# Activation products with an operand in PSUM, one clock-keeping matmul among the logits, and the norm's factor in the selection matrix

## The diff under test

- The clamped up values and their product with the gate stay in `bank[1]`; the last product of the activation reads them from there and writes `act` in SBUF.
- `h2` keeps the rows before the norm's factor and the shift. The factor `stat[:, 22 + t]` now stands in `S_j`, and the shift `sh2x` is added as the gathered rows are copied out of `bank[3]`. `h2_rows` goes away, and what waited for it waits for `xw_turn_ready`.
- Of the four `keep_warm` products one stands ahead of the second `logits`; each has 512 columns and other operands.

```diff
@@ -175,7 +175,8 @@
         rstd1 = gB[:, 4096:4608]
         sqout = gB[:, 4096:5120]
         sqp = gB[:, 4608:5120]
-        g1b, sh2b, w2b = (gB[:, 1024 * i:1024 * (i + 1)] for i in range(3))
+        g1b, w2b = (gB[:, 1024 * i:1024 * (i + 1)] for i in (0, 2))
+        sh2x = gB[:, 4608:5120]
         down_bias = gB[:, 4096:4608]
 
         ld = pB[:, 0:2048].rearrange("p (n t) -> p n t", n=4)
@@ -275,7 +276,7 @@
         mod2_used rows2_ready rows2_out rows2_in w2_ready g2_in half_used
         eac_ready xw_ready rb_done xs_free mixg_filled mixg_read arg_ready segexp_ready segm_ready ydiag_done
         silu_ready gla_sq gst gsq yz_ready ssd_sq sst ssq mix_ready
-        op_done op_read xnew_ready nsq nst xw_turn_ready h2_ready log_done logc_done crow_ready wr_in ex_ready ex_done sel_made rank_done
+        op_done op_read xnew_ready nsq nst xw_turn_ready log_done logc_done crow_ready wr_in ex_ready ex_done sel_made rank_done
         last_jobs job_tables slots_ready s_ready gather_done xrow_ready xT_done xg_ready sel_ready sel_used gm_ready up_read sig_ready
         act_ready actT_done actT_ready sg_ready sgt_done sgt_ready y_ready scat_done moe_used moe_done
         fsq fst out_ready stored dve act pool""".split()
@@ -414,7 +415,7 @@
                     expert_unit(i, GU[e], DN[e])
 
             staged_unit(0, 1, GU[1], DN[1], staged_1[0])
-            sp.wait_ge(S["h2_ready"], 4)
+            sp.wait_ge(S["xw_turn_ready"], 4)
             staged_unit(1, 2, GU[1], DN[1], staged_1[1])
             sp.wait_ge(S["last_jobs"], 1)
             direct_units(1, 2)
@@ -529,7 +530,7 @@
             pool.wait_ge(S["kvmul_ready"], 4)
             pool.wait_ge(S["o_done"], 2)
             rows2 = mod2_rows.rearrange("r g c -> (r g c)")
-            for i, dst in enumerate((g1b, sh2b, w2b)):
+            for i, dst in ((0, g1b), (2, w2b)):
                 pool.dma_start(dst, rows2[1024 * i:1024 * (i + 1)].partition_broadcast(P)).then_inc(S["rows2_in"], 16)
             pool.dma_start(sh2col, rows2[1024:2048].rearrange("(p k) -> p k", p=P)).then_inc(S["wr_in"], 16)
             pool.dma_start(wr, A["w_router"].rearrange("(k p) e -> p k e", p=P)).then_inc(S["wr_in"], 16)
@@ -545,6 +546,8 @@
                                ).then_inc(S["down_in"], 16)
             pool.wait_ge(S["w2_ready"], 1)
             for half in range(2):
+                pool.dma_start(sh2x[64 * half:64 * half + 64, :], rows2[1024 + 512 * half:1536 + 512 * half].partition_broadcast(64)
+                               ).then_inc(S["g2_in"], 16)
                 pool.dma_start(g2x[64 * half:64 * half + 64, :], rows2[3072 + 512 * half:3584 + 512 * half].partition_broadcast(64)
                                ).then_inc(S["g2_in"], 16)
             pool.wait_ge(S["op_done"], 8)
@@ -1205,6 +1208,11 @@
             last.then_inc(S["logc_done"], 1)
             pe.wait_ge(S["misc_read"], M_MIXT[1] + 1)
 
+            def keep_warm(n):
+
+                for _ in range(n):
+                    mm(bank[3], ones, x_tm[:, 0, 0:512], start=True, stop=True)
+
             def xw_turn(t, half):
                 b = misc_begin(M_H2T + 2 * t + half)
                 pe.wait_ge(S["xw_turn_ready"], 2 * t + half + 1)
@@ -1231,12 +1239,8 @@
             mm(bank[6][:, 96:96 + NE], ones[0:1, :], crow, start=True, stop=True)
             logits(0)
             xw_turn(1, 1)
+            keep_warm(1)
             logits(1)
-
-            def keep_warm(n):
-
-                for _ in range(n):
-                    mm(bank[3][:, 0:SPAN], ones, mask[0], start=True, stop=True)
 
             def gate_up_bias(j, start=True):
 
@@ -1248,7 +1252,7 @@
                 last.then_inc(S["sel_used"], 1)
 
 
-            keep_warm(4)
+            keep_warm(3)
 
             b = bank[6]
             pe.wait_ge(S["sel_made"], 1)
@@ -1269,7 +1273,7 @@
                               h2[:, t, 512 * half:512 * half + 512], start=(t == 0), stop=(t == 1))
                 return last
 
-            pe.wait_ge(S["h2_ready"], 4)
+            pe.wait_ge(S["xw_turn_ready"], 4)
 
             def gather_first(j):
                 pe.wait_ge(S["s_ready"], j + 1)
@@ -1720,7 +1724,7 @@
                         step(last)
                 last.then_inc(S["mix_ready"], 1)
             v.wait_ge(S["late_in"], 48)
-            v.wait_ge(S["rows2_in"], 48)
+            v.wait_ge(S["rows2_in"], 32)
             TT(w2b, w2b, n2row, ALU.mult).then_inc(S["w2_ready"], 1)
             v.wait_ge(S["w2_ready"], 1)
             v.wait_ge(S["logc_done"], 1)
@@ -1750,27 +1754,18 @@
                 step.settle()
                 V.reciprocal(st, st).then_inc(S["nst"], 1)
 
-            def h2_rows(t):
-                v.wait_ge(S["nsq"], 3 * t + 3)
-                for half in range(2):
-                    c = slice(512 * half, 512 * half + 512)
-                    v.wait_ge(S["misc_filled"], M_H2T + 2 * t + half + 1)
-                    STT(out=h2[:, t, c], in0=h2[:, t, c], scalar=stat[:, 22 + t:23 + t], in1=sh2b[:, c], op0=ALU.mult,
-                        op1=ALU.add).then_inc(S["h2_ready"], 1)
-
             x_new(0, 0)
             x_new(0, 1)
             x_stats(0)
             x_new(1, 0)
-            h2_rows(0)
             x_new(1, 1)
             x_stats(1)
-            h2_rows(1)
 
             TS(job_sel, part_no[0:PARTS * NE, :], 0.0, None, ALU.is_equal).then_inc(S["sel_ready"], 1)
 
             for t in range(2):
                 v.wait_ge(S["log_done"], t + 1)
+                v.wait_ge(S["nsq"], 3 * t + 3)
                 if t == 0:
                     step(V.tensor_copy(logc, bank[6][:, 96:96 + NE]))
                     step.settle()
@@ -1824,7 +1819,7 @@
             def select_tokens(slots, own):
 
                 for t in range(2):
-                    last = TS(S_j[:, t, :], slots, own[:, t, :], None, ALU.is_equal)
+                    last = TS(S_j[:, t, :], slots, own[:, t, :], stat[:, 22 + t:23 + t], ALU.is_equal, ALU.mult)
                 last.then_inc(S["s_ready"], 1)
 
             def select_gates(slots2, own, gate):
@@ -1839,7 +1834,7 @@
 
             def xrow_copy(j):
                 v.wait_ge(S["gather_done"], j + 1)
-                V.tensor_copy(xrow, bank[3]).then_inc(S["xrow_ready"], 1)
+                TT(xrow, bank[3], sh2x, ALU.add).then_inc(S["xrow_ready"], 1)
 
             def xg_copy(j):
                 v.wait_ge(S["xT_done"], j + 1)
@@ -1854,13 +1849,13 @@
 
                 v.wait_ge(S["moe_used"], NPAIR * j + GPAIR)
                 TS(gm, bank[0], LIMIT, None, ALU.min).then_inc(S["gm_ready"], 1)
-                TS(act, bank[1], LIMIT, -LIMIT, ALU.min, ALU.max).then_inc(S["up_read"], 1)
+                TS(bank[1], bank[1], LIMIT, -LIMIT, ALU.min, ALU.max).then_inc(S["up_read"], 1)
                 v.wait_ge(S["up_read"], 2 * j + 1)
                 v.wait_ge(S["gm_ready"], j + 1)
-                STT(out=act, in0=act, scalar=1.0, in1=gm, op0=ALU.add, op1=ALU.mult).then_inc(S["up_read"], 1)
+                STT(out=bank[1], in0=bank[1], scalar=1.0, in1=gm, op0=ALU.add, op1=ALU.mult).then_inc(S["up_read"], 1)
                 v.wait_ge(S["up_read"], 2 * j + 2)
                 v.wait_ge(S["sig_ready"], j + 1)
-                TT(act, act, sig, ALU.mult).then_inc(S["act_ready"], 1)
+                TT(act, bank[1], sig, ALU.mult).then_inc(S["act_ready"], 1)
                 v.wait_ge(S["sgt_done"], j + 1)
                 v.wait_ge(S["scat_done"], j + 1)
                 V.tensor_copy(SGT, bank[2][:, 0:256].rearrange("p (t c) -> p t c", t=2)).then_inc(S["sgt_ready"], 1)
@@ -1881,6 +1876,7 @@
             select_gates(slot_no, RT[:, :, 0:1], GT[:, :, 0:1])
             v.wait_ge(S["ranks_read"], 1)
             last_jobs(nc, S, step, cnt[:, 2, :], cnt[:, 0, :], cnt[:, 1, :], ints[:, 2 * (NJ + 1):], ones)
+            v.wait_ge(S["g2_in"], 64)
             xrow_copy(0)
             xg_copy(0)
             v.wait_ge(S["gates_T"], 1)
@@ -1891,7 +1887,6 @@
                     step(last)
             last.then_inc(S["gates_T_read"], 1)
             v.wait_ge(S["down_in"], 32)
-            v.wait_ge(S["g2_in"], 32)
             for half in range(2):
                 rows = slice(64 * half, 64 * half + NE)
                 TT(down_bias[rows, :], down_bias[rows, :], g2x[rows, :], ALU.mult).then_inc(S["down_scaled"], 1)
```

## What the kernel has to compute

```python
h2 = rmsnorm(x, norm2) * (1.0 + sc2) + sh2                      # (256, 1024)
logits = h2 @ w_router + b_router                               # 32 experts
top_val, top_idx = lax.top_k(logits, 4); gates = softmax(top_val)
# for the tokens of each expert e:
gu = h2[toks] @ w_gate_up[e] + b_gate_up[e]
gate, up = gu[:, :1024], gu[:, 1024:]
gate = minimum(gate, 7.0); up = clip(up, -7.0, 7.0)
y = ((up + 1.0) * gate * sigmoid(1.702 * gate)) @ w_down[e] + b_down[e]
out[toks] += y * gates
x = rmsnorm(x + g2 * out, final_norm)
```

## The kernel as it stood

| what | us |
|---|---|
| median of 3 runs (lowest, highest) | 1271.48 (1270.86, 1273.11) |
| the profiled execution's own time | 1273.56 |
| its span in the profile | 1271.8 |
| TensorE matmuls busy | 1210.0 (95%) |
| GpSimd busy | 770.9 (61%) |
| VectorE busy | 481.7 (38%) |
| ScalarE busy | 152.8 (12%) |
| mean DMA rate over the span | 357 GB/s |
| mean granted clock of TensorE | 0.985 of full speed |

### Its profile

One profiled execution on the slowest core, in us unless ns is written; L12 is line 12 of the kernel. 1 busy time (PEld: TensorE's weight loads), 2 busy tenths in 40 slices (PEclk: granted clock), 3 DMA queues, 4 the chain that ended last, 5 costly groups with the idle time before them and its releaser, 6 DMA issues.

```text
span 1271.8 us, 16521 instructions
## 1 busy us (share of the span) xinstructions
PE 1210.0 (95%) x5844; PEld 508.8 (40%) x5845; DVE 481.7 (38%) x852; ACT 152.8 (12%) x266; POOL 770.9 (61%) x787
## 2 busy tenths in 40 slices
PE   4999999899999999999999999999999999999997
PEld 2434788765333333333333333333333333333332
DVE  4177321737433433323443332233322323343323
ACT  3131211542001000000000000010000000100001
POOL 4000320101268868888888888888886888888830
PEclk8989999998999999999999999999999999999999
DMA  9588522437799989999999999999999899999992
GB/s 320 228 331 349 212 73 78 146 109 271 284 428 429 427 330 424 429 426 429 428 428 429 428 429 429 429 428 428 429 429 429 342 426 429 429 429 428 429 428 95
DMA packets 43400, 454.58 MB, mean 357 GB/s; under 512 B 5880, under 2 KB 7992, under 8 KB 15216
## 3 DMA queue, kind: packets, MB, share of 16 engines
q1 hardware_dynamic: 40688, 447.77, 84.4%
q0 software_dynamic: 2688, 6.49, 1.7%
HBM read 452.78 MB, written 1.46 MB: 357 GB/s over the span
## 4 chain that ended last, share of the span: by engine, by line
PE 68%; DMA 16%; DVE 7%; POOL 5%; issue 3%; SPq 1%; ACT 0%; POOLq 0%; DVEq 0%; ACTq 0%
PE bank L1349 26%; PE bank L1376 14%; DMA pf<-in_w_gate_up 12%; PE bank L917 6%; POOL ring L565 5%; PE bank L971 5%; PE bank L1268 3%; PE bank L1174 2%; DVE sS L1863 2%; DMA gB<-in_w_down 2%; PE bank L1363 1%; DVE sS L1860 1%; PE bank L1286 1%; DMA ring<-in_w_mod 1%; PE bank L839 1%
## 5 line engine op out<-in xcount | busy, mean ns | idle before, releaser
L1349 PE MATMUL bank<-ring,pf 128*64 128x512 f32 x2176 | 476.2, 593 | 12.9 <-POOL ring L565 12.1
L565 POOL COPY ring<-pf 128x1024 f32<-128x1024 f32 x232 | 237.8, 1068 | 86.9 <-DMA pf<-in_w_gate_up 69.0
L565 POOL COPY ring<-hA 128x1024 f32<-128x1024 f32 x236 | 241.3, 1065 | 66.3 <-DMA hA<-in_w_gate_up 36.3
L1349 PEld LDWEIGHTS bank<-ring,pf 128*64 128x64 f32 x2176 | 154.6, 137 | 314.6 <-issue 281.5
L565 POOL COPY ring<-gB 128x1024 f32<-128x1024 f32 x236 | 245.5, 1083 | 47.4 <-DMA gB<-in_w_down 25.0
L1376 PE MATMUL bank<-ring,modrow 128*64 128x512 f32 x1088 | 248.2, 597 | 0.0
L1856 DVE TENSOR_SCALAR pf<-bank 128x512 f32<-128x512 f32 x34 | 23.5, 691 | 371.2 <-PE bank L1349 371.2
L1376 PEld LDWEIGHTS bank<-ring,modrow 128*64 128x64 f32 x1088 | 79.0, 136 | 137.6 <-issue 133.5
L799 ACT ACTIVATE sS<-pf 128x512 f32<-128x512 f32 x34 | 21.5, 631 | 884.3 <-DVE pf L1856 884.3
L1268 PE MATMUL bank<-cB,pf 128*64 128x512 f32 x280 | 75.3, 617 | 1.1 <-DVE pf L1827 1.1
L917 PE MATMUL bank<-hA,ring 128*128 128x512 f32 (+1 forms) x192 | 70.8, 525 | 0.0
(11 more groups left out here) (343 smaller groups left out, 926.2 us busy)
## 6 DMA issues: line engine op xcount, KB each, us to landing
pf<-in_w_gate_up SPq DMA_DIRECT2D x58, 2048.0 KB, 10.3
hA<-in_w_gate_up SPq DMA_DIRECT2D x30, 2048.0 KB, 10.3
gB<-in_w_gate_up SPq DMA_DIRECT2D x30, 2048.0 KB, 10.3
hA<-in_w_down SPq DMA_DIRECT2D x29, 2048.0 KB, 10.3
gB<-in_w_down SPq DMA_DIRECT2D x29, 2048.0 KB, 10.3
ring<-in_w_mod SPq DMA_DIRECT2D x24, 1024.0 KB, 12.2
ring<-in_w_gate_up SPq DMA_DIRECT2D x10, 2048.0 KB, 9.1
ring<-in_w_in SPq DMA_DIRECT2D x12, 1024.0 KB, 9.3
```

The source lines that it names most:

```text
L565: nc.gpsimd.tensor_copy(pair(i)[:, cols], stage[s][:, cols]).then_inc(exp_loaded[i], 4)
L1349: last = mm(b[64 * half:64 * half + 64, :], xg[:, k, :], w[:, col + 512 * half:col + 512 * half + 512], start=(first and k == 0), stop=(k ...
```

## Forecast, written ahead of the run

Bound by turns: TensorE's chain of waits from the routing to about 457 us and from about 970 us to the end, the weight stream between. Sum: 1271.5 - 2.4 - 5.0 - 1.3 = 1262.8 us, range 1259.5 to 1267.0.

## Measured

| | before | after |
|---|---|---|
| median of 5 runs, us (lowest, highest) | 1270.86 (1269.5, 1273.11) | 1264.99 (1263.17, 1266.92) |
| profiled execution's own time / its span, us | 1273.56 / 1271.8 | 1266.92 / 1265.2 |

What follows compares the result with a forecast made beforehand.

Steps and rivals of the forecast that it cites:

- the largest term: Eleven jobs from 973 us on: TensorE's wait for the activation before its transposes ends, about 5.0 us won.
- 692 ns for both: Activation's two products, 1241 and 916 ns on average out of SBUF: about 692 ns each with one operand in PSUM.
- 2.4 us ahead of the stream's first pause: Four jobs before the pause near 450 us: waits of 1.1, 0, 1.0 and 0.3 us end, moving the stream earlier.
- 1.3 us in the front: At the selection: one 512-column product among the logits may keep the clock, up to 2.5 us won, else 0.8 lost.
- The middle: Over 458 to 966 us the weight stream is the limit at 427 GB/s; nothing saved there shortens the run.
- The way to a slower time: PSUM writes slow VectorE: wait grows 0.4 us in fifteen jobs, front loses 0.8 us: 1278 us; chance of slower 0.03.

## Afterwards

### Why the prediction was right in the size of the main term, and wrong in the others

The prediction was 1262.8 us, 8.7 us faster than the 1271.5 us at its start, with a range of 1259.5 to 1267.0; measured were 1264.99 us, 5.9 us faster than 1270.86 us in the same series. The time lies in the range because the largest term, 5.0 us, came true. The other two, 3.7 us together, brought 0.6 us between the two profiled runs, and no run shows them in its time.

**The main cause: from about 968 us to the end TensorE sets the pace, and there the activation was ready later than TensorE.** In a job TensorE transposes the activation, and before the change it waited for it; with both products of the activation reading PSUM, VectorE has it ready in time. The prediction put 5.0 us on the eleven jobs from 973 us on; the wait stood in seven of them. The time from TensorE's last wait for weights to the end fell from 302.41 to 297.43 us, 4.98 us. With the activation's products alone in PSUM it was 297.45 us and the kernel's time had a ratio of 0.9963 to before; with everything but them it was 302.57 us and the ratio 1.0005. With the products in PSUM only from job 23 on the ratio was 0.9955, and with them only up to job 22 it was 0.9998. The size came right because it was read from the gap that TensorE really had in each job (27.94 us for a job with the wait against 26.90 without), and not from what VectorE saves.

**Why the products are short.** The prediction took 692 ns for both, from another product with one operand in PSUM; they took 699 and 691 ns. The long forms are collisions with GpSimd's copies. Before, in the timeline of one job:

```profile
1055.22 4.91 POOL L565 COPY ring<-gB 128x1024 f32<-128x1024 f32 x4 [0.91 <-DMA gB<-in_w_gate_up]
...
1056.71 1.08 DVE L1860 SCALAR_TENSOR_TENSOR sS<-sS,pf 128x512 f32<-128x512 f32 x1
1057.82 1.41 DVE L1863 TENSOR_TENSOR sS<-sS 128x512 f32<-128x512 f32 x1
...
1059.29 0.74 PE L1363 MATMUL bank<-ident,sS 128*128 128x128 f32 x4 [0.65 <-DVE sS L1863]
```

Four copies that take 3.99 us undisturbed took 4.91 us, and the products 1.08 and 1.41 us where 0.69 us is the time of either without a copy beside it. The same kernel shows that in its last job, 29 us after GpSimd's last copy: both products out of SBUF are short, and TensorE doesn't wait.

```profile
1250.31 0.69 DVE L1860 SCALAR_TENSOR_TENSOR sS<-sS,pf 128x512 f32<-128x512 f32 x1
1251.03 0.69 DVE L1863 TENSOR_TENSOR sS<-sS 128x512 f32<-128x512 f32 x1
...
1252.16 0.75 PE L1363 MATMUL bank<-ident,sS 128*128 128x128 f32 x4
```

With one operand in PSUM both kept 0.69 to 0.70 us in all 34 jobs, beside copies too. The Trainium skill, "SBUF — State Buffer", section "Who interferes with whom", says that a VectorE instruction with two SBUF inputs contends with a GpSimd instruction that reads SBUF, while one with at most one SBUF input, outside its modes that use two ports, does not. The traces agree.

**The step that failed first: 2.4 us ahead of the stream's first pause.** The stream pauses near 450 us until TensorE frees a buffer. The reasoning was that what TensorE gains ahead of that moves the pause and all behind it. It overlooked that TensorE was close behind the weights already. Once it no longer waited for the activation, it waited for the weights: from 308 to 446 us 2.3 us of the one wait became 1.6 us of the other. The kernel after, at the place:

```profile
428.61 3.65 PE L1353 MATMUL bank<-ring,pf 128*64 128x512 f32 x16 [0.35 <-POOL ring L568]
433.51 3.65 PE L1353 MATMUL bank<-ring,pf 128*64 128x512 f32 x16 [1.24 <-POOL ring L568]
```

From the first gate/up matmul to the end of the pause the time fell from 141.01 to 140.56 us, 0.45 us; in the kernel with the products alone it was 140.02 us. Two other kernels kept the products in SBUF in all the jobs ahead of the pause, one with everything but the activation's products, one with them in PSUM only from job 23 on. They took 139.80 and 139.92 us, no more than the five with a product or both from PSUM (139.78 to 140.76 us), and TensorE waited for the activation there for 0.7 us in two times where it had been 2.3 us in three. So the 2.4 us were the wait of one profiled run and no fixed cost, and the difference between runs is as large as what is left of the term.

**The second: 1.3 us in the front.** One of the four products that only keep TensorE busy was put among the router's products (the logits), and the clock was kept that far: the granted clock was 1.00 instead of 0.50 at 302 to 304 us, and the products on the selection began at 303.25 instead of 305.83 us, 2.0 us sooner once the 0.61 us that this run was ahead are taken off. That it was this product, and not the other changes of the front, was not run by itself. TensorE then stood nearly idle (0.79 us busy in 304 to 306 us), the clock fell, and the first gather took 3.47 us where it had taken 1.94. From the output projection to the first gate/up matmul 0.14 us were left in the profiled run. The prediction followed the clock to the end of the selection and not to the next matmuls. The fall did not come in every run: the six kernels with this same front needed 31.97, 31.96, 32.01, 31.57, 30.43 and 30.43 us for this stretch in their profiled runs, against 32.11 and 32.18 us with the old one. In the times nothing of the front shows, a ratio of 1.0005 (0.9995 to 1.0015) with all but the activation's products. The whole change was 1.9 us faster in the medians than the activation's products alone, but their intervals overlap. Why the 1.7 us of the good case leave no trace in the medians is open; that kernel's profiled run was its fastest, so that it can't stand for the rest. The profiled runs of the kernels before and after were each the slowest of theirs, so that what the front did in their faster runs is not shown.

**The middle.** That time saved while the stream sets the pace is worth nothing held: 516.01 us before and 515.59 after, with 18.9 us less of GpSimd's busy time over the span. With the products in PSUM only in jobs 0 to 22 that stretch took 516.01 us. The time went from one wait to the other: from 340 us on 14.1 us of waiting for the activation are gone, and the waiting for weights grew from 12.1 to 20.8 us.

**The way to a slower time**, that results written to PSUM take VectorE much longer, did not come: the clamp took 690 ns into PSUM against 681 into SBUF.

### What to carry to other kernels

Where two engines set the pace by turns, price a saving only in the stretch where its own engine ends last, and take it from the gap of the engine that waits; just behind such a wait look how near the next one stands, for a gap that closes may open again as a wait for data. A VectorE product with two SBUF operands beside an engine that copies SBUF can cost twice its time, and one operand left in PSUM, where the matmul put it anyhow, is enough to end that. A clock kept up for one stretch has to be followed to the next matmuls behind it.

### What the runs showed of the hardware that was not expected

The granted clock after the selection was not the same in runs of the same front code. With the products from PSUM in jobs 23 to 33 only, and then with only the first product in PSUM, the windows behind the selection read

```profile
302.00:304.00 2.00, 0.79 (x6) 0.50 (x7) 1.67 (x10) 0.00 (x0) 0.00 (x0) 1.00 0.95 395
304.00:306.00 2.00, 2.00 (x16) 0.71 (x12) 1.30 (x7) 0.00 (x0) 0.00 (x0) 1.00 0.96 410
```

```profile
302.00:304.00 2.00, 0.79 (x9) 0.70 (x10) 1.64 (x9) 0.00 (x0) 0.00 (x0) 0.93 1.00 360
304.00:306.00 2.00, 2.00 (x6) 0.74 (x8) 1.26 (x7) 0.00 (x0) 0.00 (x0) 0.50 0.98 418
```

TensorE was busy for the same 0.79 us in 302 to 304 us in both, its gathers began 0.3 us apart (303.60 and 303.92 us), and one ran at 2.4 GHz and the other at 1.2 GHz, 1.6 us longer. The Trainium skill, "TensorE: Matmul & The Clock Gate", section "What's actually happening", gives just these two levels and lets how busy the engine has recently been choose between them. The two levels are those of the rows; what made the two runs differ they do not show.

The same SBUF product can be long or short in one place of the program. With one of the two products moved to PSUM, the other met GpSimd's copies less often (978 ns on average from 968 us on against 1208 before). Both engines' instructions lengthen when they meet, so that one collision less may shift the others; that this is the reason was not shown.

Runs of one kernel lie several microseconds apart, and the slower ones have the lower mean granted clock. With the products in PSUM only up to job 22, seven runs at 0.989 to 0.991 took 1268.76 to 1270.11 us, and five at 0.983 to 0.987 took 1271.81 to 1274.73 us. In the profiled runs much of this lies at the start. The kernel before and the one with only the activation's products in PSUM have the same code up to the output projection; they reached its group of 24 records at 280.26 and 278.27 us, with a granted clock of 0.87 and 1.00 over the first 40 us. With only the last product in PSUM the clock there was 0.83, and the group came at 282.38 us. A gain of a few microseconds is therefore better read from a fixed point on than from the whole span.
